# Value products of block two's attention in two column halves and in pairs of tasks, and compression's first product in halves

**Profile.** How to read it: one execution, slowest core, us unless ns; L and a number is a source line. 1 busy time by engine, 2 the same in 40 slices (tenths; PEclk the granted TensorE clock), 3 DMA queues, 4 the chain that set the end, 5 groups by cost and what they waited for, 6 DMA issues and landing times.

```text
span 2942.9 us, 42856 instructions
## 1 busy us (share of the span) xinstructions
PE 2902.9 (99%) x15832; PEld 2416.3 (82%) x15832; DVE 1515.8 (52%) x3195; ACT 839.2 (29%) x1963; POOL 1937.1 (66%) x2192
## 2 busy tenths in 40 slices
PE   9999999999999999999999999999999999999999
PEld 8888888788888878888888878888888888888887
DVE  3444345577721775777124746663234654673332
ACT  1221223322211533222012226652102224663110
POOL 6656554899977788999775961116778683213776
PEclk9999999999999999999999999999999999999999
DMA  4222221222222222222323320112233321111222
GB/s 148 83 88 84 86 83 65 80 97 97 94 100 93 79 86 78 96 100 97 110 87 129 108 86 30 37 37 74 99 115 115 108 98 61 44 30 44 93 95 92
DMA packets 71502, 252.07 MB, mean 86 GB/s; under 512 B 8576, under 2 KB 9600, under 8 KB 70528
## 3 DMA queue, kind: packets, MB, share of 16 engines
q1 hardware_dynamic: 66976, 234.91, 24.2%
q10 hardware_dynamic: 4320, 14.42, 1.3%
HBM read 239.87 MB, written 2.10 MB: 82 GB/s over the span
## 4 chain that ended last, share of the span: by engine, by line
PE 91%; DVE 4%; POOL 2%; issue 2%; ACT 1%; DMA 0%; DVEq 0%; ACTq 0%; SPq 0%; POOLq 0%
PE bank L421 25%; PE bank L423 24%; PE bank L422 24%; PE bank L2155 4%; PE bank L462 2%; PE bank L2140 2%; PE bank L448 1%; POOL w_lo L2508 1%; PE bank L453 1%; PE bank L449 1%; PE bank L2121 1%; DVE at_st L2248 1%; PE bank L1840 1%; POOL w_hi L2504 1%; PE bank L1559 0%
## 5 line engine op out<-in xcount | busy, mean ns | idle before, releaser
L2508 POOL TENSOR_TENSOR w_lo<-w_raw,w_hi 128x256 fp32r<-128x256 f32 x1728 | 1406.2, 845 | 36.0
L2504 POOL TENSOR_SCALAR w_hi<-w_raw 128x1024 fp32r<-128x1024 f32 x432 | 488.4, 1131 | 940.4 <-PE bank L423 850.8
L421 PE MATMUL bank<-in_hi,w_hi 128*128 128x512 f32 x1408 | 554.5, 394 | 0.7 <-POOL w_lo L2508 0.7
L423 PE MATMUL bank<-in_hi,w_lo 128*128 128x512 f32 x1408 | 548.7, 390 | 0.0
L422 PE MATMUL bank<-in_lo,w_hi 128*128 128x512 f32 x1408 | 548.3, 389 | 0.0
L421 PE MATMUL bank<-z_hi,w_hi 128*128 128x512 f32 x976 | 392.9, 403 | 0.0
L423 PE MATMUL bank<-z_hi,w_lo 128*128 128x512 f32 x976 | 381.4, 391 | 0.0
L422 PE MATMUL bank<-z_lo,w_hi 128*128 128x512 f32 x976 | 381.0, 390 | 0.0
L423 PEld LDWEIGHTS bank<-in_hi,w_lo 128*128 128x128 f32 x1408 | 264.3, 188 | 55.7
L421 PEld LDWEIGHTS bank<-in_hi,w_hi 128*128 128x128 f32 x1408 | 264.5, 188 | 53.8 <-issue 1.1
L422 PEld LDWEIGHTS bank<-in_lo,w_hi 128*128 128x128 f32 x1408 | 264.6, 188 | 52.9
(11 more groups left out here) (459 smaller groups left out, 5067.7 us busy)
## 6 DMA issues: line engine op xcount, KB each, us to landing
w_raw<-in_units SPq DMA_DIRECT2D x434, 512.0 KB, 3.4
o_all<-in_cmp_w ACTq DMA_DIRECT2D x4, 1024.0 KB, 4.9
x_res<-in_x ACTq DMA_DIRECT2D x4, 512.0 KB, 7.6
bias<-in_bias ACTq DMA_DIRECT2D x8, 256.0 KB, 2.6
mem_in<-in_mem ACTq DMA_DIRECT2D x2, 1024.0 KB, 7.0
nsa_q_hi<-nsa_q_hi SPq DMA_DIRECT2D x16, 128.0 KB, 2.3
nsa_q_lo<-nsa_q_lo SPq DMA_DIRECT2D x16, 128.0 KB, 2.3
out<-x_res ACTq DMA_DIRECT2D x4, 512.0 KB, 2.6
```

The source lines that it names most:

```text
L421: pe.matmul(out, hi[:, w], rh, start=start and n == 0, stop=False)
L423: last = pe.matmul(out, lo[:, w], rh, start=False, stop=stop and n == len(tiles) - 1)
L2504: d = c.s.unit_hi.on(pool.tensor_scalar(c.w_hi[s][:, :], c.w_raw[s][:, :], 1.0, 0.0, ALU.mult, ALU.add))
L2508: last = pool.tensor_tensor(c.w_lo[s][:, w], c.w_raw[s][:, w], c.w_hi[s][:, w].bitcast(F32), ALU.subtract)
```

**Starting point.**

| | us |
|---|---|
| median of 3 runs | 2945.58 |
| lowest and highest | 2944.47, 2946.3 |
| the profiled execution's own time | 2944.4 |
| its span | 2942.9 |
| TensorE (PE) busy | 2902.9 (99%) |
| PE weight loads (PEld) busy | 2416.3 (82%) |
| VectorE (DVE) busy | 1515.8 (52%) |
| ScalarE (ACT) busy | 839.2 (29%) |
| GpSimd (POOL) busy | 1937.1 (66%) |

**Task.**

```python
def _compress(x, pe, w1, w2):                       # keys and values of 31 overlapping windows of 32 tokens
    ...
    flat = blk.transpose(0, 1, 3, 2, 4).reshape(B, n_cmp, G, NSA_CMP_LEN * dk)     # 2048 long
    return jax.nn.silu(flat @ w1) @ w2              # w1: 2048 x 128
...
# compressed, selected, window (_nsa), forgetting (_fox) and memory attention, per block of 128 queries:
s = jnp.einsum('bqgrd,bkgd->bgrqk', qb, kw) * scale
p_w = _masked_softmax(s, wmask)
o_w = jnp.einsum('bgrqk,bkgd->bqgrd', p_w.astype(vw.dtype), vw)    # the value product
```

**Modification.** The new helper writes one product as two: the left operand's columns 0 to 63 to partitions 0 to 63 of the bank, and its columns 64 to 127 to partitions 64 to 127. Compression's first product and every value product go through it. In the attention loop the value products of tasks `now - 4` and `now - 3` are both formed in the even steps, and none in the odd ones. The waits of `pe_output` are as before.

```diff
+def pe_halves(pe, bank, cols, left, at, rhs, start, stop):
+
+    for h in range(0, P, P // 2):
+        m = pe.matmul(bank[h:h + P // 2, cols], left[:, at + h:at + h + P // 2], rhs, start=start, stop=stop, skip_group_check=True)
+    return m
...
     for l in range(CMP_M):
-        m = pe.matmul(b[:, 0:2 * NC], c.w1[:, l * P:l * P + P], c.xw[:, l, :], start=l == 0, stop=l == CMP_M - 1)
+        m = pe_halves(pe, b, slice(0, 2 * NC), c.w1, l * P, c.xw[:, l, :], l == 0, l == CMP_M - 1)
...
         if now < TASKS:
             pe_logits(pe, c, tasks[now])
-        if 0 <= now - 4 < TASKS:
+        if 0 <= now - 4 < TASKS and now % 2 == 0:
             pe_output(pe, c, tasks[now - 4])
+            pe_output(pe, c, tasks[now - 3])
         if 0 <= now - 2 < TASKS:
             pe_turn(pe, c, tasks[now - 2])
...
 def pe_output(pe, c, t):
     u = 5 + t.index % 2
-    o, pt, values = c.bank[u][:, 0:t.width], c.at_pt[t.index % 3], values_of(c, t)
+    pt, values = c.at_pt[t.index % 3], values_of(c, t)
...
     for s, v in enumerate(values):
-        m = pe.matmul(o, pt[:, s * P:s * P + P], v, start=s == 0, stop=s == len(values) - 1)
+        m = pe_halves(pe, c.bank[u], slice(0, t.width), pt, s * P, v, s == 0, s == len(values) - 1)
```

**Outcome.** New time over old: 1.0214, so slower.

The changed kernel takes 3007.3 us (median of 4 runs, 3003.9 to 3011.3), the kernel before beside it 2945.0 us: a ratio of 1.0214, with a 95% interval of 1.0202 to 1.0227. It is 62 us slower. The profiled execution took 3003.89 us, its span is 3002.4 us.

What follows compares the result with a forecast made beforehand. The prediction took TensorE to bound the attention. Value products 53 us plus compression 7 less width changes 26 made 34 us; less 10 us for waits, 24 us remained, giving 2921 us, range 2900 to 2945.

Steps and rivals of the forecast that it cites:

- TensorE bounds the attention: Attention stretches: TensorE busy 160.75 of 168 us, so shorter work there shortens the end until VectorE sets the pace.
- Two half-width records take 58 ns where a full one takes 113 ns: Float32 products on TensorE: two overlapping halves take 58 ns against 113, assumed to hold with 62 or 64 columns too.
- The 128-column products gain nothing: Products mem and cmp: no gain counted, since their stream already lasts about as long as their weight loads.
- Compression gives 7 us: Compression's product: its 128 records in halves save 7 us.
- A change of width: TensorE between full and half width: about 0.1 us lost each way, 26 us for 128 round trips over both layers.
- 53 - 26 = 27 us: Attention's 64-column value products: 960 records save 55 ns each, 53 us, less 26 us for switching between full and half width.
- Part comes back as waits, 10 us: Second task of a pair, formed a step earlier, waits for VectorE to store its bank: 10 us given back.
- The strongest way to the other side: Bank wait in every pair: 0.5 us in 128 pairs, 64 us against 34 gained, about 2975 us; slower had chance 0.14.

**Why the prediction was wrong.**

The forecast was 2921 us, 24 us faster, in a range of 2900 to 2945; the kernel took 3007.3 us, 62 us slower.

**The main cause** is the wait for an output bank. The value products alternate between two banks, and the second product of a pair reuses the bank of two tasks earlier. It is formed one step earlier than before, while the store that frees its bank stayed where it was: VectorE works in a fixed order and reaches that store only after the maximum, the factors and whatever else it has in the step before. With VectorE's stores put in pairs as well, ahead of that work, and TensorE's program unchanged, the kernel fell from 3007.3 to 2944.9 us: 62.4 us. TensorE's waits for these stores went from 14.0 us before the change to 64.8 us after it, and to about 4 us with the stores in pairs.

Point by point:

- *TensorE bounds the attention, so shorter products shorten the end.* Right only as long as the other engines stay ahead of it. In a stretch of 168 us of the first layer's attention TensorE was busy for 160.75 us before and for 143.32 us after.
- *Two half-width records take 58 ns where a full one takes 113 ns, also with 62 or 64 columns.* Right: 29 ns a record were measured with 62 columns and 31 ns with 64. The Trainium skill, "TensorEngine Tiling (Array Packing)", section "Tiling Modes", says that different tiles can load weights and multiply in parallel; the trace agrees, with 29 ns where a full-width record takes 113.
- *The 128-column products gain nothing.* Nearly so: their two groups went from 21.0 to 20.3 and from 14.4 to 14.1 us of busy time.
- *Compression gives 7 us.* Right: alone it gave 7.4 us (2938.1 against 2945.5 us).
- *A change of width costs about 0.1 us on each side, 0.2 us for a round trip, 26 us for 128 pairs.* Somewhat too low: with the halves kept but one task's product in every step, the timeline shows about 0.30 us in one place (0.09 going in, 0.15 coming out, 0.06 in the transposing behind), and that kernel's time makes 0.25 us of each round trip. The Trainium skill, "TensorEngine Tiling (Array Packing)", section "Tiling Modes", says that changing the tiling mode drains TensorE. The trace agrees so far, as it shows a loss on both sides of the halves in the place read. With the stores in pairs the halves net of their changes of width came to 22.3 us (2967.2 us at full width, 2944.9 us in halves), where the forecast had 53 - 26 = 27 us. A size that was a little off.
- *Part comes back as waits, 10 us.* This is the step that failed. The wait was named, but the 10 us were not worked out from anything. Forming the products in pairs costs 84 us by itself: at full width, with compression in halves, the kernel took 3022.2 us with the pairs and 2938.1 us without them. The halves then took 15 us off that (3007.3 us). VectorE is idle for a third of the time in the attention, but that did not shorten the wait, which goes by what stands ahead of the store in VectorE's order between the two products of a pair. In one place of the trace the second product started 1.57 us after the first and stood idle for 1.24 us of it, while the first gave TensorE only some 0.12 us of work (four records of 29 ns).
- *The strongest way to the other side was this wait, 0.5 us in each of 128 pairs, about 2975 us.* The mechanism was right, and so was the size of this wait in the trace: 64.8 us, though in 71 waits of 0.9 us on average and not in every pair. The kernel took another 32 us because the pairs cost 84 us and not 64, and because the halves gave back 15 us in the changed kernel's order and not 27. With the stores in pairs a second wait took the place of the first: the second product also comes too early for ScalarE's copy of its operand, the transposed probabilities, and TensorE waited 14.8 us for that copy instead of 3.4 us. With products and stores both put one step later that wait was 2.3 us, and the kernel fell by another 13.8 us, from 2944.9 to 2931.2 us.

The lower granted clock came and went with the waits: it was 0.98 and 0.97 in the two attentions of the changed kernel and 1.00 before, and with the stores in pairs the mean over the span was 0.998 again. At the two levels of 2.4 and 1.2 GHz that is about 30 us at the lower one in both attentions together, which costs at most 15 us of the 62 (an estimate from these two clocks). It followed only six of the twelve waits of 1.7 us or more, and why those six is not shown; the runs do not separate its cost from that of the waits.

What is still open: at full width, putting the stores in pairs took only 55 of the 84 us away (from 3022.2 to 2967.2 us), and what the other 29 us are was not taken apart. For products and stores both in pairs and one step later 2917 us had been worked out (2938.1 us with compression alone in halves, less 53 us for the halves, plus 32 us for the changes of width), and 2931.2 us were measured. TensorE still waits 14.9 us for stores there. That this is the missing 14 us is not shown, as no run took that wait away.

**What to carry to other kernels.**

Before two items of a software pipeline are joined into one step, go through every wait of the item that moves forward, and ask which step of the other engine signals it and what that engine's order puts ahead of the signal; move the partner's work (here the stores) by the same step. Busy shares of a stretch say nothing about this. Writing a float32 product with a right operand of 62 to 64 columns as two column halves saved about 55 ns of 113 on each of its two records here. At 0.25 to 0.30 us for a round trip of widths, a block needs five or six full-width records before that pays (an estimate from these figures).

**What the runs showed of the hardware.**

- Half-width float32 records followed each other after 29 ns with 62 columns and full-width ones after 113 ns; with 128 columns there was little to gain (20.3 against 21.0 us busy for one group).
- A round trip between full and half width, between float32 products, cost about 0.30 us in the place read and 0.25 us by the times of the runs.
- After one wait of 1.91 us TensorE's granted clock was 0.55 to 0.59 for some 4 us, and a block of 20 halves took 1.34 us instead of 0.80; after another wait of 1.91 us it stayed at 1.00.
